# Order of the last tile's second half of the down projection: by row block instead of by group of weights

### What is the reference?

```python
x = x + merged @ w_out                       # D_MODEL = 1024
h2 = rms_norm(x, norm2_g)
x = x + (jax.nn.silu(h2 @ w_ffn_gate) * (h2 @ w_ffn_up)) @ w_ffn_down   # D_FF = 2816
y = rms_norm(x, norm_f_g)                    # y_prompt, y_sample
```

### What was edited?

For tile 3 and the second 512 columns alone, TensorE takes one row block after another and sums all 22 products of it in one PSUM bank. VectorE adds one sum for each row block in place of three, and computes the scaled row of block `j` - 1 right after the addition of block `j`; that of block 4 comes last. The keys that say when a weight slot is free name the only group that is left. The order of ScalarE and GpSimd is not edited.

```diff
@@ order of the PSUM banks @@
             for hf in range(2):
-                for fgp in range(3):
+                if (ti, hf) == (3, 1):
                     for (g0, rows, j) in tsubs(ti):
-                        dense(("d", ti, hf, fgp, j))
+                        dense(("d", ti, hf, 2, j))
+                else:
+                    for fgp in range(3):
+                        for (g0, rows, j) in tsubs(ti):
+                            dense(("d", ti, hf, fgp, j))
@@ VectorE @@
             def Dn(ti):
                 for hf in range(2):
-                    for fgp in range(3):
+                    for fgp in (range(3) if (ti, hf) != (3, 1) else [2]):
                         for (g0, rows, j) in tsubs(ti):
                             ps = ps_full(e, ("d", ti, hf, fgp, j))
                             e.wait_ge(S["xn2"], mk["T2", ti, j])
-                            if fgp:
+                            if fgp and (ti, hf) != (3, 1):
                                 e.wait_ge(S["down"], mk["down", ti, hf, fgp - 1, j])
                             ...
+                            if (ti, hf) == (3, 1) and j:
+                                y_row(3, j - 1)
+                if ti == 3:
+                    y_row(3, 4)
...
                 Dn(ti)
-            for (g0, rows, j) in tsubs(3):
-                y_row(3, j)
@@ TensorE @@
+            def last_down(e, ti):
+                for (g0, rows, j) in tsubs(ti):
+                    key = ("d", ti, 1, 2, j)
+                    ps = ps_open(e, key)
+                    for fc in range(NFT):
+                        wd = w_ready(e, ("fd", ti, 1, fc // 4)).rearrange("p (k c) -> p k c", c=512)
+                        ins = e.matmul(ps[0:rows, :], lhsT=hT[:, fc, j * 128:j * 128 + rows], rhs=wd[:, fc % 4, :], start=(fc == 0), stop=(fc == NFT - 1))
+                    ins.then_inc(ps_sem(key), 1)
+
             def Dn(ti):
                 for hf in range(2):
+                    if (ti, hf) == (3, 1):
+                        last_down(e, ti)
+                        continue
                     for fgp in range(3):
@@ when a weight slot is free @@
-                    wfree["fd", ti, hf, g] = bank_count(("d", ti, hf, g // 2, sl))
+                    wfree["fd", ti, hf, g] = bank_count(("d", ti, hf, 2 if (ti, hf) == (3, 1) else g // 2, sl))
```

### What did one profiled run look like?

How to read it: one execution, slowest core, us unless ns; L and a number is a source line. 1 busy time by engine, 2 the same in 40 slices (tenths; PEclk the granted TensorE clock), 3 DMA queues, 4 the chain that set the end, 5 groups by cost and what they waited for, 6 DMA issues and landing times.

```text
span 1300.9 us, 21414 instructions; the slowest of 8 cores (1288.5 to 1300.9 us)
## 1 busy us (share of the span) xinstructions
PE 1031.6 (79%) x6486; PEld 565.4 (43%) x6486; DVE 671.9 (52%) x1318; ACT 522.7 (40%) x1099; POOL 236.4 (18%) x201
## 2 busy tenths in 40 slices
PE   2868764470634948999999999999999989789993
PEld 1445433340412414444444544444544448368841
DVE  4892379960333334565455556455555445334443
ACT  4877732260535414443063644044654133222102
POOL 0587473200125010122010112010021101000000
PEclk9899886795756988999999999999999999889997
DMA  8433535997964996498487343766243348134412
GB/s 239 144 98 113 101 66 85 153 126 107 219 107 92 192 185 180 103 171 219 134 251 200 122 128 120 190 220 201 102 131 116 127 162 245 49 129 134 153 57 67
DMA packets 56590, 186.67 MB, mean 143 GB/s; under 512 B 12160, under 2 KB 18464, under 8 KB 55296
## 3 DMA queue, kind: packets, MB, share of 16 engines
q1 hardware_dynamic: 42944, 128.86, 32.9%
q0 software_dynamic: 13536, 56.43, 25.0%
HBM read 204.85 MB, written 37.03 MB: 186 GB/s over the span
## 4 chain that ended last, share of the span: by engine, by line
PE 47%; DMA 8%; DVE 7%; issue 5%; ACT 4%; POOL 3%; DVEq 0%; ACTq 0%; POOLq 0%; SPq 0%
PE ps L2148 14%; PE ps L2168 12%; PE ps L2109 10%; PE ps L2126 4%; DMA arena<-wcast 4%; DMA wcast<-wst 3%; PE vv L1992 2%; DVE arena L1573 2%; POOL arena L1438 2%; ACT arena L1852 2%; DVE arena L1584 1%; DMA vws<-arena 1%; ACT arena L1941 1%; PE vv L2011 1%; PE ps L1982 1%
## 5 line engine op out<-in xcount | busy, mean ns | idle before, releaser
L2148 PE MATMUL ps<-arena 128*128 128x512 bf16 (+1 forms) x1760 | 316.5, 340 | 0.7 <-ACT arena L1902 0.7
L2148 PEld LDWEIGHTS ps<-arena 128*128 128x128 bf16 x1760 | 171.1, 99 | 131.7 <-issue 4.6
L2168 PE MATMUL ps<-arena 128*128 128x512 bf16 (+1 forms) x748 | 163.2, 379 | 0.0
L2109 PE MATMUL ps<-arena 128*128 128x512 bf16 (+1 forms) x800 | 150.5, 345 | 13.3 <-ACT arena L1871 6.7
L1927 ACT ACTIVATE arena<-ps 128x512 f32<-128x512 f32 (+1 forms) x110 | 56.7, 515 | 168.8 <-PE ps L2148 165.7
L1716 DVE SCALAR_TENSOR_TENSOR arena<-ps,arena 128x512 f32<-128x512 f32 (+1 forms) x102 | 70.4, 691 | 90.7 <-PE ps L2168 90.5
L2109 PEld LDWEIGHTS ps<-arena 128*128 128x128 bf16 x800 | 79.2, 100 | 79.0 <-issue 19.8
L2168 PEld LDWEIGHTS ps<-arena 128*128 128x128 bf16 (+1 forms) x748 | 71.9, 97 | 90.4 <-issue 4.7
L1438 POOL TENSOR_TENSOR arena<-arena 128x1024 bf16<-128x1024 f32 x32 | 60.4, 1895 | 273.8 <-DVE arena L1586 273.8
L1688 DVE SCALAR_TENSOR_TENSOR arena<-arena,ps 128x512 f32<-128x512 f32 (+1 forms) x110 | 64.2, 584 | 85.0 <-ACT arena L1927 82.9
L1692 DVE TENSOR_TENSOR arena<-ps,arena 128x512 bf16<-128x512 f32 (+1 forms) x110 | 64.7, 588 | 63.0 <-PE ps L2148 55.0
(11 more groups left out here) (247 smaller groups left out, 1465.6 us busy)
## 6 DMA issues: line engine op xcount, KB each, us to landing
arena<-wcast SPq DMA_DIRECT2D x192, 512.0 KB, 4.7
wcast<-wst POOLq DMA_DIRECT2D x48, 512.0 KB, 16.1
arena<-xo POOLq DMA_DIRECT2D x32, 512.0 KB, 10.5
y<-arena POOLq DMA_DIRECT2D x16, 512.0 KB, 4.7
arena<-xp SPq DMA_DIRECT2D x14, 512.0 KB, 4.9
arena<-xo SPq DMA_DIRECT2D x13, 512.0 KB, 4.2
arena<-w_u SPq DMA_DIRECT2D x1, 2048.0 KB, 12.5
arena<-kd SPq DMA_DIRECT2D x8, 256.0 KB, 11.8
```

The costliest lines, as they stand in the source:

```text
L2109: ins = e.matmul(ps[:, 0:n], lhsT=w[:, kc, dc], rhs=x[:, kc, c0:c0 + n], start=(kc == 0), stop=(kc == nk - 1))
L2148: ins = e.matmul(ps[:, 0:n], lhsT=w[:, kc, ff * 128:(ff + 1) * 128], rhs=h2T[:, kc, lc:lc + n], start=(kc == 0), stop=(kc == 7))
L2168: ins = e.matmul(ps[0:rows, :], lhsT=hT[:, fgp * 8 + kc, j * 128:j * 128 + rows], rhs=wd[kc // 4][:, kc % 4, :], start=(kc == 0), stop=(kc ...
```

### How fast was the old version?

| | before |
|---|---|
| time, median of 3 runs | 1301.83 us (1300.93 to 1304.98) |
| profiled execution, its own time | 1302.52 us |
| its span on the slowest core (core 5) | 1300.9 us |
| spans of the 8 cores | 1288.5 to 1300.9 us |
| TensorE busy | 1031.6 us (79%) |
| VectorE busy | 671.9 us (52%) |
| ScalarE busy | 522.7 us (40%) |
| down projection's products in the chain that ended last | 12% of the span |

### What was expected?

TensorE was taken to bound the last half, the gain lying in the tail: 3.9 us earlier issue plus up to 0.7 us landing, 3.9 to 4.6, taken as 4.2; 1301.8 - 4.2 = 1297.6 us, range 1295.8 to 1300.2.

### What happened to the run time?

The edit saved 0.59% of the run time.

| | before | after |
|---|---|---|
| median of 4 runs | 1302.82 us | 1296.35 us |
| profiled execution, its own time | 1302.52 us | 1296.39 us |
| its span on the slowest core | 1300.9 us | 1294.9 us |
| TensorE busy | 1031.6 us | 1030.6 us |
| VectorE busy | 671.9 us | 666.9 us |

The ratio after to before is 0.9941, with a 95% interval from 0.992 to 0.9962: faster by 0.59%, or 7.7 us of 1302.8 (5.0 to 10.4). The ratio leaves out one execution of the changed kernel, of 1308.31 us, in which the cores of one die had a lower granted clock than the others; the median contains it.

What follows compares the result with a forecast made beforehand.

Steps and rivals of the forecast that it cites:

- The products of the last half take as long as before: Second half of the last down projection: the 110 products, only reordered, keep their end near 1280.1 us; TensorE busy 24.11 us.
- The way it named to a slower kernel: Same half: new order halves the granted clock for half of 24 us, costing 12 us, about 1310 us; slower: chance 0.04.
- Fewer additions bring nothing by themselves: Same half: ten additions fewer on VectorE, which had idle time there, gain nothing by themselves.
- The norms of blocks 0 to 2 lie under the products, and block 3's row fits in between: Tail: blocks finish about 4.8 us apart, block 3's row runs 1281.1 to 1282.6, last store issued 3.9 us earlier.
- The landing: Last tile's stores, from issue to landing: with only block 3's store and the small one left, up to 0.7 us saved.
- What follows the landing stays: End of the span, after the last store has landed: no change.

### Why was the prediction right on the mechanism and too small in size?

The change makes the kernel faster by 0.5 to 0.6%: the ratio was 0.9941 (0.992 to 0.9962) first, and 0.9949 (0.993 to 0.9968) in a second comparison. From the 1301.8 us that the prediction started with, these ratios give 1294.1 and 1295.2 us; it had said 1297.6, and 1295.8 at the lowest. The main cause: the five row blocks of the last tile no longer finish together behind the last product. On the mean of eight cores, the time from TensorE's last product to the end of the span falls from 21.20 to 15.02 us. Of that, 4.02 us are an earlier issue of the last store, because the other four final norms (square and root on ScalarE, reciprocal and scaled row on VectorE) are out of its way: three are done before the last product, and the fourth's scaled row fits in while ScalarE squares the last block. The other 2.15 us are its quicker landing, mainly because three large stores have left the queue: with these three left out of the kernel before, the last store landed 1.70 us sooner.

Point by point:

- **The products of the last half take as long as before: right.** The prediction held that the change leaves these 110 products as they are, only in another order. TensorE is busy with them for 24.01 us at a granted clock of 1.00, the full level of 2.4 GHz, after 24.11 before. (Where they end scatters by over 10 us from core to core, so it is the duration that shows this.) The way it named to a slower kernel, a fall of the granted clock, did not come.
- **Fewer additions bring nothing by themselves: right.** With three banks and three additions for each block put back, the rest of the change kept, the tail was 15.07 us, against 15.02 with the whole change. So summing all 22 products in one bank is not what pays.
- **The norms of blocks 0 to 2 lie under the products, and block 3's row fits in between: right.** The prediction had the last store issued 3.9 us earlier; it was 4.02. It takes both halves of the change. With row blocks on TensorE but the scaled rows behind the last addition, the last issue came 8.76 us after the last product, against 8.82 before and 4.80 after: VectorE then does five rows in a line. With the rows between the additions but TensorE's old order, it came after 8.97 us, because the blocks ended 1.3 us apart while an addition and a row take 2.07 us. In the changed kernel blocks end 4.75 us apart.
- **The landing: the step that failed.** The prediction said that an emptier queue "may save up to 0.7 us more", and put about 0.3 us of that into its sum. It measured 2.15 us: the last store landed after 4.55 us on the mean of eight cores before (4.0 to 6.0; a second execution had 4.12) and after 2.40 us, on each of them, with the change. With that, the prediction's own sum would have been about 6.0 us, close to the 6.2 of the tail.

  The prediction does not say how it came to 0.7 us; a fall from 4.55 to 3.8 us, the quickest landing that it had read before, would be 0.75. But that 3.8 us belongs to the first of the four stores of 512 KB, issued while no other DMA was under way: a large store that met an empty queue. Such a store gains nothing more from the change. The first large store landed after 3.7 to 4.2 us on the eight cores before, and with the change all four, 4.7 to 4.8 us apart, after 3.6 to 4.2; the small one, of 64 KB, after 2.4. So the quickest large store was no bound for the small one.

  With the three large stores left out of the kernel before, and nothing else changed, the last landing took 2.85 us and the tail 19.29 us: the crowd accounts for 1.70 us of the 2.15 (1.27 against the second execution). The other 0.45 us go with the distance to the store ahead: the last landing came 4.3 us after that store's issue both there (1.45 + 2.85) and in the changed kernel (1.91 + 2.40). A run that changes this distance alone is missing.

  The Trainium skill's page "DMA: Bandwidth & Descriptors", in its table of two cost components, gives about 2.0 us fixed and a share for the bytes at 436 GB/s; the estimate by it is 2.15 us for 64 KB. The trace's 2.40 us lies 0.25 us above it, for a store with a large one 1.91 us ahead; the 4.55 us in the crowd are not in the formula.
- **What follows the landing stays: right.** 7.83 us before, 7.82 after.

The sum by the tail is 5.8 us (20.75 against 14.99 us, the two kernels in one turn) to 6.2 us (the first two profiles); the prediction had 4.2. The ratios give 7.7 us (5.0 to 10.4) of 1302.8 and 6.6 us (4.2 to 9.1) of 1300, so both intervals hold the tail's sum. Whether the rest, 0.4 to 1.9 us at the middle of the intervals, belongs to the change stays open: nothing in the profiles ahead of the last product points to it. The end of TensorE's products scatters over the cores from 1267.8 to 1280.1 us within one execution of the kernel before, and the mean over the cores was 1274.9 and 1268.5 us in two executions of that same kernel, more than all that is left to explain.

The same scatter limits what the ratios of the part changes tell. Row blocks on TensorE alone, the three stores left out, and the rows between the additions alone gave 0.9968, 0.9962 and 0.9967, where about 0.15% below or less had been expected. Their tails are shorter than in the first profile of before by only 0.5, 1.9 and 1.5 us (0.04 to 0.15%). Each interval (the widest 0.993 to 1.0006) holds what the tail gives. The medians of the same runs lie nearer to the tails, at 0.9985, 0.9983 and 0.9987: of the 28 runs of before that these ratios count, three took 1311.9 to 1314.1 us, while the median of all is 1300.2. The kernel before, run against itself on another chip, gave 1.0003 (0.9989 to 1.0017). The verdicts on the part changes therefore rest on the tails. These differ between the cores of one execution by 0.2 us at most in the changed kernel, by up to 2.0 us where the stores crowd, and by 0.45 us between the means of two executions of the kernel before; the 6 us of the whole change are far outside that.

### What carries over to other kernels?

Where a kernel ends in products, a norm and a store for each of several blocks, order the last products so that the blocks finish one by one, further apart than the busiest engine needs for one block (here 2.07 us for an addition and a row on VectorE, with blocks 4.75 us apart), and let that engine's program take a block's norm as soon as it is there. Either half alone left the last store's issue where it was here. Count the tail in three terms: last product to last issue, issue to landing, landing to end. Read the landings store by store, with the size of each and what lay ahead of it in the queue: the quickest of a group can be a large store that met an empty queue, and says little of a small one. A gain of a few us at the end of a kernel can be read from the tails of all cores in one profile, where the time of the whole needs many runs.

### What did the runs show of the hardware that was not expected?

- A 64 KB store issued 1.5 us behind the last of four 512 KB stores, themselves 1.4 to 1.5 us apart, lands after 3.9 to 6.0 us (two executions, eight cores each); with 4.7 to 4.8 us between the large ones and 1.9 us behind the last, after 2.4 us, on all eight cores. In every profile of this case it lands 0.1 to 0.6 us after the large store ahead of it has landed. A 64 KB store with nothing ahead of it was not run.
- Between the last landing and the end of the span lie 7.7 to 7.9 us on every core of every kernel here but one; with three stores of the kernel before left out it is 7.6. The Trainium skill's page "Runtime: NRT & Kernel Launch", in its breakdown of what the runtime adds around a kernel, counts about 1.5 us for a barrier, 1.5 us for resetting semaphores and 2 us for a last barrier with the rings: 5.0 us as an estimate by that page. Whether these lie within the 7.8 us, and what fills the rest, no run here shows.
